# Two transformer blocks on one core: the first attention's chain, two-part row spreads in fp32r, and the cross keys' product moved ahead of the first FFN

## The edit

The first attention's sums of squares are taken by TensorE directly from the squares of its last four heads; the ScalarE table is named before the attention; the sum of attention goes to a bank of its own; the mean folds of the convolution are taken one ahead and one within the attention's norm; inputs of the projection are prepared right behind their scaling. Per-head rows are kept as a rounded part on partitions 0 to 15 and its remainder on 32 to 47, in fp32r, and spread by one fp32r matmul with ones at both. The first column group of `w_xkv_2` is a GEMM of its own, `xk`, between `w_out` and `ffn`, over a memory prepared beside `w_out`; its unscaled result is stored to DRAM, and loaded back and scaled before the cross attention.

```diff
+        def w_twice(w, at, shift):
+
+            v = w.rearrange("(c p) n -> p c n", p=P)
+            return lambda i, k0, kn: [(slice(0, kn), slice(b, b + n), v[:, k0:k0 + kn, at:at + n])
+                                      for b, n in ((0, shift), (shift, P - shift))]
...
+            Gemm("xk", 1, [group(w_cols(A["w_xkv_2"], 0, W), 4, out=(ar, XS, 0), kind="raw")], lambda k: xm2[:, k]),
...
-                             [group(w_cols(A["w_in_2"], 4096, 128), 4, at=[0], out=(ar, BA, 0))] +
+                             [group(w_twice(A["w_in_2"], 4096, 32), 4, at=[0], out=(ar, BA, 0), parts=2)] +
...
-            Gemm("xkv", 1, [group(w_cols(A["w_xkv_2"], 0, W), 4, out=(ar, XK, 0)),
-                           group(w_cols(A["w_xkv_2"], W, W), 4, out=(ar, XVN, XH // 2), kind="v")], lambda k: xm2[:, k], rs_x, column=2),
+            Gemm("xkv", 1, [group(w_cols(A["w_xkv_2"], W, W), 4, out=(ar, XVN, XH // 2), kind="v")], lambda k: xm2[:, k], rs_x, column=2),
...
-                side = 1 if g.name in ("uq", "qkv_a") else 0
+                side = 1 if g.name in ("uq", "ffn", "qkv_a", "xq") else 0
...
+            if kind == "raw":
+                return
...
-                sum_quarter(pe, "mix", STATS["mix"][2] - 1)
...
-        TAIL = MIXED | {"mix", "ff", "final"}
+        TAIL = MIXED | {"attn", "mix", "ff", "final"}
...
+        def sum_attn(pe):
+
+            r, before, _ = STATS["attn"]
+            pe.wait_ge(st_done, r)
+            pe.wait_ge(summed, before + 1)
+            nc.tensor.matmul(sum_out("attn"), ones[:], ssq[:, 0, :], start=True, stop=False)
+            pe.wait_ge(attn_sq, 1)
+            for c in range(3):
+                nc.tensor.matmul(sum_out("attn"), ones[:], sq_buf[1][:, c, :], start=False, stop=False)
+            pe.wait_ge(squares, squares_before("attn") + 2)
+            nc.tensor.matmul(sum_out("attn"), ones[:], sq_buf[1][:, 3, :], start=False, stop=True).then_inc(st_sum, 1)
...
-            act.preload_act_table_set(LN_EXP)
+            if name != "attn":
+                act.preload_act_table_set(LN_EXP)
...
-            return nc.tensor.matmul(ps[:, bank, hh * T:(hh + 1) * T], ident[0:16, h:h + 1].to_broadcast([16, P]),
+            return nc.tensor.matmul(ps[:, bank, hh * T:(hh + 1) * T], sel[:, h:h + 1].to_broadcast([48, P]),
                                     rows, start=True, stop=True)
+
+        def two_parts(dve, rows, v, v_lo):
+
+            dve_chain.link(dve, nc.vector.tensor_copy(rows, v))
+            low = rows[32:48, :]
+            return nc.vector.tensor_tensor(low, v_lo, low.bitcast(F32), ALU.subtract)
...
-            newton(dve, v, y, rows).then_inc(hn_done, 1)
+            dve_chain.link(dve, newton(dve, v, y, y))
+            two_parts(dve, rows, y, st_y[32:48, :]).then_inc(hn_done, 1)
...
-        sp_v, sp_y, sp_t = (half[0:16, k, :] for k in range(3))
-        row_b, row_g = ar[0:16, RBETA, :], ar[0:16, RG, :]
-        rows_hn = ar[0:16, RQK, :]
-        g_nat = small[:, :, 16:32]
+        sp_v, sp_y, sp_t = (half[0:48, k, :] for k in range(3))
+        row_b, row_g = half[0:48, 3, :], half[0:48, 1, :]
+        rows_r = sb("rows_r", [48, 3, T], F32R, a_ar + RQK * KB)
+        rows_hn, rows_b, rows_g = (rows_r[:, k, :] for k in range(3))
...
+            two_parts(dve, rows_b, row_b, half[32:48, 3, :]).then_inc(parts_done, 1)
...
-            rows_over(row_g, 8, 0, "G_rows")
+            pe.wait_ge(parts_done, 2)
+            rows_over(rows_g, 8, 0, "G_rows")
...
-            yield from idle(3)
+            yield from idle(2)
...
-            yield from idle(4)
+            yield from idle(2)
+            act.wait_ge(o_kept, 7)
+            nc.scalar.activation(sq_buf[1][:, 0:3, :], span(attn_src, 4, 3), ACT.Square).then_inc(attn_sq, 1)
+            yield
+            act.wait_ge(o_kept, 8)
+            nc.scalar.activation(sq_buf[1][:, 3:4, :], span(attn_src, 7, 1), ACT.Square).then_inc(squares, 1)
...
+        def w_out_act(act):
+
+            yield from conv_norms_act(act)
+            for c in range(0, DC, 2):
+                prep_act(act, "memk", mem_src, gain_of("mem"), lambda c: (mem_in, 16), None, None, c, 2)
+                yield
+
+        def w_out_dve(dve):
+
+            yield from conv_norms_dve(dve)
+            for c in range(0, DC, 2):
+                prep_dve(dve, "memk", mem_src, gain_of("mem"), None, c, 2)
...
+            pool.wait_ge(conv_pe, 2)
+            pool.wait_ge(x_lo, PREPS["attn"][0] + PREPS["attn"][1])
+            pool.dma_start(ar[:, MEM:MEM + DC, :], A["mem"]).then_inc(mem_in, 16)
+            pool.wait_ge(evicted, G["xk"].e0 + 2)
+            pool.dma_start(xk_d, ar[:, XS:XS + XH, :]).then_inc(xk_out, 16)
...
+            gated_done = 6 + 2 * ADDS + 2
+            pool.wait_ge(applied, gated_done)
+            pool.wait_ge(xk_out, 16)
+            pool.dma_start(ar[:, XK:XK + XH, :], xk_d).then_inc(xk_back, 16)
...
             attention_act(act, ATTN["latent"], attn_squares_act(act))
-            square_act(act, "attn", 1, attn_src, 4, lambda c: (o_kept, c + 1))
             root(act, "attn")
+            act.wait_ge(conv_pe, 1)
+            prep_act(act, "attn", attn_src, gain_of("attn_out"), lambda c: (applied, 1), None, "ukv", 0, 2)
             root(act, "mean")
-            act.wait_ge(conv_pe, 1)
-            prep_act(act, "attn", attn_src, gain_of("attn_out"), lambda c: (applied, 1 if c < 2 else 2), None, "ukv")
-            filler = conv_norms_act(act)
+            prep_act(act, "attn", attn_src, gain_of("attn_out"), lambda c: (applied, 2), None, None, 2, 6)
+            filler = w_out_act(act)
             next(filler)
             run_("w_out", filler)
-            ahead_("ffn")
+            finish(filler)
+            ahead_("xk")
+            g, nxt = G["xk"], G["ffn"]
+            split_act(act, g, 0, 4)
             root(act, "mix")
-            ready_act(act, "ffn", gain_of("pre_ffn"), lambda c: (x_added, c + 1), "w_out", G["ffn"])
-            run_("ffn", stat=["ffn"], done=DC // 2)
+            rows = lambda c, n, after=None: prep_act(act, "ffn", xs, gain_of("pre_ffn"), lambda c: (x_added, c + 1), None, after, c, n)
+            rows(0, 2, "w_out")
+            for u in range(5, 8):
+                split_act(act, g, 0, u)
+                rows(2 * u - 8, 2)
+            square_act(act, "ffn", 0, xs, 4)
+            for u in range(4):
+                if u == FIRST:
+                    finish(evict_act(act, g, 0, g.groups[-1]))
+                split_act(act, nxt, 0, u)
+                rows(8 + 2 * u, 2)
+                if u % 2:
+                    square_act(act, "ffn", 1 + u // 2, xs, 4)
+            split_act(act, nxt, 0, 4)
+            square_act(act, "ffn", 3, xs, 4)
+            act.wait_ge(xk_out, 16)
+            run_("ffn", stat=["ffn"], done=5)
...
+            def add_mix():
+
+                g, nxt = G["xk"], G["ffn"]
+                low = lambda c, n: prep_dve(dve, "ffn", xs, gain_of("pre_ffn"), None, c, n)
+
+                def add(c0, n):
+                    dve.wait_ge(geared, c0 + n)
+                    apply(dve, mix_out, n, c0)
+                    x = xt[:, c0:c0 + n, :]
+                    nc.vector.tensor_tensor(x, x, span(mix_out, c0, n), ALU.add).then_inc(x_added, n)
+
+                n0 = apply.n
+                split_dve(dve, g, 0, 4)
+                refine(dve, "mix")
+                add(0, 2)
+                low(0, 2)
+                split_dve(dve, g, 0, 5)
+                add(2, 2)
+                low(2, 2)
+                split_dve(dve, g, 0, 6)
+                add(4, 4)
+                low(4, 2)
+                split_dve(dve, g, 0, 7)
+                low(6, 2)
+                split_dve(dve, nxt, 0, 0)
+                add(8, 4)
+                low(8, 2)
+                reduce_dve(dve, "ffn", 0, 4)
+                split_dve(dve, nxt, 0, 1)
+                low(10, 2)
+                split_dve(dve, nxt, 0, 2)
+                add(12, 2)
+                low(12, 2)
+                finish(evict_dve(dve, g, 0, g.groups[-1]))
+                reduce_dve(dve, "ffn", 1, 4)
+                split_dve(dve, nxt, 0, FIRST)
+                add(14, 2)
+                low(14, 2)
+                reduce_dve(dve, "ffn", 2, 4)
+                split_dve(dve, nxt, 0, 4)
+                assert apply.n == n0 + ADDS
...
-            conv_sums_dve(dve)
-            reduce_dve(dve, "attn", 1, 4)
-            refine(dve, "attn")
+            mean_fold(dve, 0)
+            conv_out_dve(dve)
+            refine_dve(dve, "attn", between=lambda: mean_fold(dve, 1))
             apply(dve, attn_src, 2)
+            prep_dve(dve, "attn", attn_src, gain_of("attn_out"), None, 0, 2)
             apply(dve, attn_src, 6, 2)
-            prep_dve(dve, "attn", attn_src, gain_of("attn_out"))
-            filler = conv_norms_dve(dve)
+            prep_dve(dve, "attn", attn_src, gain_of("attn_out"), None, 2, 6)
+            filler = w_out_dve(dve)
             next(filler)
```

(111 more changed lines are left out.)

30 lines of the change are left out of this document (16 added, 14 removed).

## What the kernel has to compute

```python
# first block
mix = concat([rmsnorm(silu(layernorm(conv31(a * sigmoid(g))))), rmsnorm(attn)]) @ w_out
x = x + rmsnorm(mix, post_mix_norm)
hf = rmsnorm(x, pre_ffn_norm)
x = x + rmsnorm((silu(hf @ w_gate) * (hf @ w_up)) @ w_down, post_ffn_norm)
# second block
proj = rmsnorm(x, mix_norm) @ w_in_2        # gated delta rule (q, k l2-normed per head,
                                            # rows beta and g per head) and block attention
x = x + concat([o_gdn, o_moba]) @ w_out_2
q = rmsnorm(x, xattn_norm) @ w_xq           # 4 heads of 128
k, v = split(rmsnorm(mem, mem_norm) @ w_xkv)  # 256 memory tokens of width 2048
x = x + softmax(q k' / sqrt(128)) v @ w_xo
x = x + conv_ffn(x)
```

## Baseline

| | before |
|---|---|
| median of the runs | 2622.0 us |
| profiled execution: time / span | 2621.72 / 2619.9 us |
| TensorE busy (PE) | 2520.7 us, 96% |
| VectorE busy (DVE) | 1658.8 us, 63% |
| ScalarE busy (ACT) | 1266.8 us, 48% |
| one fold of squares on VectorE (three adds, in the chain near 332 us) | 0.69 + 0.61 + 0.44 us |
| mean DMA rate | 167 GB/s |
| one split on VectorE (L447, 128x1024) | 1217 ns mean |
| one low part of an input (L940, 128x256) | 480 ns mean |
| chain of waits, shares of the span | PE 88%, DVE 7%, ACT 3%, issue 1%, DMA 1% |

### One profiled run, no edit

The page is one execution under the profiler, slowest core; times in us unless marked ns, Lnnn a source line. Parts: engine busy times, 40 slices in busy tenths (PEclk is TensorE's granted clock), DMA queues, the critical chain, the costliest instruction groups (busy, mean ns, idle before and its releaser), DMA issues.

```text
span 2619.9 us, 37766 instructions
## 1 busy us (share of the span) xinstructions
PE 2520.7 (96%) x14866; PEld 2210.0 (84%) x14866; DVE 1658.8 (63%) x2173; ACT 1266.8 (48%) x1627; POOL 62.7 (2%) x57
## 2 busy tenths in 40 slices
PE   8999898999999999989999999998999999999997
PEld 7877697888888888878889989886888888888886
DVE  6898756666656554547776436765767676665454
ACT  5455555444444443445453345654644545444342
POOL 0000000000000000000003210000000000000000
PEclk9999899999999999999999999999999999999999
DMA  6553144655565555544542235453455555565553
GB/s 240 176 145 113 49 158 132 193 183 186 191 191 185 185 192 176 193 161 154 183 164 97 97 121 177 161 181 125 153 186 191 192 184 186 190 192 187 183 184 122
DMA packets 236033, 436.26 MB, mean 167 GB/s; under 512 B 14408, under 2 KB 32856, under 8 KB 235792
## 3 DMA queue, kind: packets, MB, share of 16 engines
q1 hardware_dynamic: 232384, 423.66, 49.9%
q0 software_dynamic: 2240, 6.80, 0.8%
q10 hardware_dynamic: 1296, 4.19, 0.4%
HBM read 432.51 MB, written 3.69 MB: 166 GB/s over the span
## 4 chain that ended last, share of the span: by engine, by line
PE 88%; DVE 7%; ACT 3%; issue 1%; DMA 1%; SPq 0%; DVEq 0%; ACTq 0%
PE ps L799 46%; PE ps L802 23%; PE ps L808 3%; PE ps L810 3%; PE ps L811 3%; DVE w_lo L447 2%; DVE ar L1219 1%; PE ps L1479 1%; PE ps L785 1%; ACT w_hi L441 1%; PE ps L788 1%; PE ps L787 1%; PE ps L1252 1%; PE ps L2086 1%; PE ps L2092 1%
## 5 line engine op out<-in xcount | busy, mean ns | idle before, releaser
L447 DVE TENSOR_TENSOR w_lo<-w_raw,w_hi 128x1024 fp32r<-128x1024 f32 (+3 forms) x820 | 994.3, 1217 | 774.4 <-ACT w_hi L441 772.3
L799 PE MATMUL ps<-x,w_hi 128*128 128x512 f32 x4064 | 1289.4, 399 | 44.5 <-issue 19.4
L441 ACT ACTIVATE w_hi<-w_raw 128x1024 fp32r<-128x1024 f32 (+3 forms) x820 | 853.4, 1045 | 921.8 <-PE ps L802 801.9
L802 PEld LDWEIGHTS ps<-x,w_lo 128*128 128x128 f32 x4064 | 769.9, 189 | 182.9
L802 PE MATMUL ps<-x,w_lo 128*128 128x256 f32 x4064 | 803.3, 279 | 0.0
L799 PEld LDWEIGHTS ps<-x,w_hi 128*128 128x128 f32 x4064 | 625.1, 190 | 48.3 <-issue 36.7
L799 PE MATMUL ps<-h,w_hi 128*128 128x512 f32 x1408 | 444.2, 397 | 4.3 <-DVE w_lo L447 4.3
L802 PEld LDWEIGHTS ps<-h,w_lo 128*128 128x128 f32 x1408 | 265.4, 188 | 62.9
L802 PE MATMUL ps<-h,w_lo 128*128 128x256 f32 x1408 | 277.3, 278 | 0.0
L799 PEld LDWEIGHTS ps<-h,w_hi 128*128 128x128 f32 x1408 | 215.0, 189 | 5.1 <-DVE w_lo L447 4.9
L808 PE MATMUL ps<-x,w_hi 128*128 128x256 f32 x640 | 188.5, 294 | 8.1 <-issue 6.3
(11 more groups left out here) (307 smaller groups left out, 1710.5 us busy)
## 6 DMA issues: line engine op xcount, KB each, us to landing
w_raw<-in_w_gate SPq DMA_DIRECT2D x88, 1024.0 KB, 5.1
w_raw<-in_w_up SPq DMA_DIRECT2D x88, 1024.0 KB, 5.2
w_raw<-in_w_down SPq DMA_DIRECT2D x88, 1024.0 KB, 5.1
w_raw<-in_w_in SPq DMA_DIRECT2D x79, 1024.0 KB, 5.1
w_raw<-in_w_out SPq DMA_DIRECT2D x32, 1024.0 KB, 5.1
w_raw<-in_w_xkv SPq DMA_DIRECT2D x8, 1024.0 KB, 5.0
w_raw<-in_w_uq SPq DMA_DIRECT2D x18, 256.0 KB, 3.7
w_raw<-in_w_ukv SPq DMA_DIRECT2D x16, 256.0 KB, 3.9
```

The source lines that it names most:

```text
L441: nc.scalar.activation(w_hi[:, u % HIS, 0:ks.stop - ks.start, cs], w_raw[:, slot(g, j), ks, cs], ACT.Copy)\
L447: nc.vector.tensor_tensor(w_lo[:, slot(g, j), ks, cs], w_raw[:, slot(g, j), ks, cs], w_hi[:, u % HIS, 0:ks.stop - ks.start, cs].bitcast(F3 ...
L799: nc.tensor.matmul(bank, w_h(k, cs), x(k).rearrange("p a n -> p (a n)"), start=(n == 0 and k == 0), stop=False)
L802: ins = nc.tensor.matmul(bank[:, T:2 * T], w_l(k, cs), x(k)[:, 0, :], start=False, stop=(final and k == ks.stop - 1))
```

## Forecast, written ahead of the run

TensorE, busy for 96% of the span, was taken as the bound. Spreads 16, attention's end 6 less 1.5, gate 10, old place and DRAM trips less 5: 25.5 us, so 2596.5, predicted as 2597 us, range 2585 to 2609 us.

## On the chip

New time over old: 0.9963, so close to no change.

The changed kernel took 2612.5 us (median of 7 runs, 2608.52 to 2613.63), the kernel before beside it 2622.0 us (2619.68 to 2624.81): ratio 0.9963, 95% interval 0.9952 to 0.9974, so 9.5 us by medians, or 0.37%, faster. The forecast was 2597 us, with a range of 2585 to 2609 us. The profiled execution took 2608.52 us, the lowest of the seven; its span is 13.2 us under that of before, and as it lies 4.0 us under the median of its own kernel, some 4 us of this are luck.

What follows compares the result with a forecast made beforehand.

Steps and rivals of the forecast that it cites:

- the moved key product: Cross keys' product, 192 times 0.12 us or 23 us, moved into the gap before the first FFN: 10 gained, 5 returned.
- the gate before the first FFN: TensorE idles 8.36 of 30 us there at reduced clock; the key product covers the wait: 10 us gained.
- its old place: Value product alone, some 20 us, must cover 24 us of VectorE's work for the next queries: 4 us returned.
- The spreads: 48 spreads costing TensorE 23.0 us become single fp32r passes, roughly 6 us in all: 16 us counted as gained.
- the attention's end: First attention's end, before the projection: 6 of 14 us gained, less 1.5 us in the sum for the convolution's norms.
- its unlikely way to the slow side: VectorE's some 40 us before the FFN and the keys' store stall TensorE 30 us together: about 2627 us; given little.
- trips through DRAM: Two trips through DRAM, counted with the key product's old place, may cost 1 us more.
- no idle time in 281 us: TensorE idles 0.04 us in the stretch holding most spreads, so their 17 us fall out almost whole.
- The 1 to 2 us to be given back by the convolution's norms: At the first attention's end, the convolution's norms must be ready earlier, which gives 1 or 2 us back.
- The table load moved ahead: At the first attention's end, with direct sums and two pieces prepared early, to take 6 of 14 us.

## Looking back

### Why the prediction was wrong

The change made the kernel 9.5 us faster (2622.0 to 2612.5 us, 0.37%), where 25 us had been forecast. The direction was right, and the size lies outside the range of 2585 to 2609 us. The main cause is the moved key product: it was priced as a gain of 5 us (10 at the gate before the first FFN, less 5 at its old place) and costs 6 to 10. With it put back alone, the kernel took 2606.9 us, 5.6 us less than with all changes. The spreads gave less than their 16 us as well, and the attention's end more than its 4.5; these two misses, some 6 to 8 less and 5 more, cancel for the most part.

**The gate before the FFN, forecast a gain of 10 us: failed.** The forecast said that the key product "covers the wait and keeps the clock": it took TensorE's idle time of 8.36 us, plus slow clock, as a gap that 22 us of product would fill. It filled the gap in front: from the projection's end to the FFN's start 15.5 us were added for 22.3 us of product (8 units at 2.79 us), 6.8 us saved. But the FFN's stretch then grew from 759.2 us (in both kernels that have the shorter attention chain but not the move) to 766.3 us, all of it within the first 28 us, which took 7.1 us back. So 22.6 us were added for 22.3 us of product, and nothing was gained. The gap was not TensorE's lack of work but the length of a row of work on ScalarE and VectorE: the mix's norm, additions, high and low parts. The product brought eight splits and its eviction into this row. So TensorE waited 8.2 us in four pieces where, in the kernel before, it had waited 8.4 in one and 1.1 in another, and its granted clock in the second half was 0.87. With 5.2 us of VectorE's multiplications by the mix's norm left out, the kernel was 4.1 us faster, and the stretch from the projection to the second mixer 4.2 us shorter; that the rest of the wait has the same cause is read from the chain of waits and not shown by a run. The prediction did name this mechanism, but as its unlikely way to the slow side, and priced the same 40 us of VectorE work at nothing in its sum.

**The old place, forecast a loss of 4 us: too small, and for the wrong reason.** The product left 22.3 us, and the stretch from the memory's product to the cross attention shrank by 15.2, so 7.1 were lost. The forecast set VectorE's 24 us against the whole value product of some 20. But the preparation of the queries' input stands still until the memory's norm, which is summed after four units of product: only the four behind it covered the rest, where twelve had. (VectorE's pause for that norm, 4.26 us, stood in the trace of the kernel before.) And ScalarE was as full as VectorE: cutting the low parts on VectorE to a sixteenth shortened TensorE's wait from 5.56 to 4.60 us, cutting the high parts on ScalarE too brought it to 2.56. A microsecond set aside for trips through DRAM was not seen: no wait of TensorE ends with one. The move's balance at its two places is 22.6 us against 15.2, a cost of 7.4. By whole kernels it is 5.6 us with the new spreads and 10.4 with spreads in fp32 (2622.9 against 2612.5 us), each within 4 to 5 us; from the projection's last matmul to the cross attention alone it is 6.6 and 8.6.

**The spreads, forecast 16 us: measured 8 to 10.** A spread is the matmul that copies one row over all partitions. Four take 0.67 us and not 4 x 0.12 = 0.48, so TensorE was freed of 12 x 1.25 = 15.0 us. Of these, 11.1 us came out of the second product of the mixer (ten groups, less a new wait of 1.18 us on ScalarE's decay factors). The two groups in the second output projection gave nothing: the next product there waits for VectorE's row of norms, low parts and a split, which released it 15.6 us after the start of that projection, and 15.8 us with spreads in fp32. TensorE was there 2.5 us sooner only to wait 2.83 us instead of 0.55. That stretch grew by 1.3 us, or 2.5 with the key product at its old place; the granted clock around the wait was 0.83 to 0.91, where with fp32 spreads it was 1.00. Put back to fp32 alone, the spreads cost the kernel 10.4 us (10.1 from the projection to the cross attention). Where the keys are at their old place, kernels with and without the new spreads differ by 5.6 us (8.0 over the same part). The forecast read "no idle time in 281 us" as "nothing stands close behind"; it said only that the waits were hidden.

**The attention's end, forecast 4.5 us net: measured 9.4.** This step was mis-sized low. With this part of the change alone the kernel took 2612.5 us. The projection started 7.9 us sooner in that trace (5.0 to 7.4 us in the others that have this part), and took 1.4 us less, which is within its chance. Splitting the sum took TensorE's 3.78 us for two quantities, and the mean's folds, out of the attention's path. The 1 to 2 us to be given back by the convolution's norms did not appear. The table load moved ahead gave nothing: in the kernel before it was over 5.7 us before its root could start. How the gain divides between the other steps, no run shows.

### What to carry to other kernels

An idle stretch on the bounding engine can be filled from elsewhere only if the filler brings no work for the engines whose row ends that stretch; count the row (splits, additions, parts) on both helper engines and compare it with the cover, unit by unit, from the moment at which it can start. Work that leaves a place was also covering something there. When an instruction group on a fully busy engine gets cheaper, look for the release that comes next behind it: the saving can end there.

### What the runs showed of the hardware

- A spread of 256 columns costs TensorE 0.48 us in fp32 (4 in 1.92 us, two records each) and 0.17 us in fp32r (4 in 0.67 us), where fp32r matmuls in a long row start 0.12 us apart. What makes up the rest, no run isolates.
- A reduced clock stood beside a wait of under 3 us on TensorE. The second output projection with its wait of 2.83 us, with the key product at its old place (granted clock 0.83, third column from the right):

```profile
1630.00:1650.00 20.00, 17.16 (x84) 14.72 (x83) 18.89 (x34) 17.82 (x30) 0.00 (x0) 0.83 0.40 139
```

and the same stretch of the kernel with the attention's chain alone, with a wait of 0.55 us (granted clock 1.00):

```profile
1640.00:1660.00 20.00, 19.45 (x109) 16.52 (x108) 18.78 (x34) 18.03 (x32) 0.00 (x0) 1.00 0.44 146
```

  But in the kernel before it was 0.91 there with no idle time at all, right behind the fp32 spreads, so the wait is not shown to be the cause:

```profile
1650.00:1670.00 20.00, 20.00 (x105) 17.13 (x104) 18.79 (x34) 18.23 (x32) 0.00 (x0) 0.91 0.41 142
```

- At the start of the changed kernel's projection (granted clock 0.50 from 293 to 296, the lower level of 1.2 GHz) matmuls of 256 columns start 0.21 us apart (295.38, 295.59); later, at full clock, 0.12 us. By the Trainium skill, "TensorE: Matmul & The Clock Gate", section "Wait — 56ns, not 53.3ns?", starts lie N / 1.2 GHz apart while the array is cold, by estimate 0.213 us for 256 columns; the trace agrees.
- A table load of ScalarE took 1.28 us, and nothing more was lost around it. In the changed kernel's second output projection an Exp ends at 1644.18, the load for the SiLU follows 0.02 us later, and the SiLU starts 1.30 us after the load's start:

```profile
1644.19 1.28 ACT L1902 ACT_TABLE_LOAD   x1
1645.49 1.06 ACT L1902 ACTIVATE ar<-ar 128x1024 f32<-128x1024 f32 x1
```

  By the Trainium skill, "ScalarE: Activation LUTs", section "What ACT_TABLE_LOAD costs", the load itself takes about 1283 ns; the trace agrees.
